# A decoder layer's decode step: layer norm among the attention's last two blocks, small transposes behind the eighth k-step, taps moved forward

## The chip, the cores and the metric

One core of one Trainium2 chip runs the whole program. TensorE (PE) multiplies; VectorE (DVE), ScalarE (ACT) and GpSimd (POOL) compute beside it; SyncE (SP) issues most transfers. The five run their own instruction lists and meet only at semaphores. The metric is the device time of one execution in microseconds. The three timed runs of the kernel before took 1786.88, 1793.38 and 1798.42 us, the median is 1793.38.

## The reference, cut to what matters

A decoder layer on 1024 prompt tokens and 8 sample tokens (1032 rows, `D_MODEL` 1024). The change lies in the parallel head group: sparse attention (8 heads of 64) beside a convolution module (512 channels), both feeding one output projection.

```python
h = rmsnorm(x, lw['norm_mix'])
q, k, v, qi, ki, wi, glu = jnp.split(h @ lw['w_in'], ...)
a = attn_fn(q, k, v, qi, ki, wi)                 # top-256 keys of each row, position bias, softmax
u = glu[..., :D_CONV] * jax.nn.sigmoid(glu[..., D_CONV:])
u_ext = jnp.concatenate([conv_prev, u], axis=1)
c = jax.nn.silu(layernorm(causal_dwconv(u_ext, lw['conv_dw'], lw['conv_db']), ...))   # 31 taps, 512 channels
x = x + jnp.concatenate([a, c], axis=-1) @ lw['w_o']
x = x + mem_attend(rmsnorm(x, ...), ...)         # 256 memory tokens, normed and projected
# then the ConvFFN: up projection, 3 taps, gate, down projection
```

The layer norm runs over the 512 channels of each row.

## The kernel before, in words

Activations lie with channels on the 128 partitions and rows along the free dimension, so a sum over channels is a matmul with a matrix of ones (`norm_sum`, and for the layer norm L2437 for the sums and L2453 for the sums of squares). Large products are made of three passes, high by high and two cross terms of a split of each factor. A weight tile is loaded by SP (`load(j)`, L650, into two buffers, after `w_lo` of tile j−1), split by POOL (L789 `w_hi`, L791 `w_lo`) and used by PE (L2072).

**The start.** PE takes the first column tile of the input projection in eight k-steps for all 1032 rows (`gemm_raw`), while the norm of the input is still being computed. `beside(k)` puts small work behind k-steps: transposes of convolution weights (`cwr`, `fwr`, `cfr`), column sums, and products with a Toeplitz matrix for the position bias (L2101). Behind it come units of the indexer and of the other columns; `mem_between(x)` puts transposes of the memory tokens (`mem_turn`, L2064) behind units 6 and 7. ACT copies each result out of PSUM and squares the tokens; DVE sums the squares (L1486); PE multiplies the sums by ones (L2188).

**The attention.** 64 items, one for each block of 128 queries and head, in order of the blocks. For an item PE makes the logits (L2400 and around), DVE adds bias and mask and takes the maximum (L1761 for the two nearest key blocks, L1765 for the others), ACT takes the exponential, PE transposes it, ACT and DVE copy it, and PE multiplies with the values (L2418). From block 2 on, DVE's add takes its bias from `nb`, which POOL makes by adding the position bias to the selection mask in strips of four heads (L859): two strips a block. DVE waits for the strip at heads 0 and 4 of a block. A strip may be written once the adds of the same half of the block before are done.

**The convolution.** 31 taps for each of four groups of 128 channels. DVE does groups 0 and 1 (124 half-row taps, L1676 and L1679): `TAPS_SAMPLE` counts those in the two parts of the sample's attention, `TAPS_IN` those behind each item of blocks 0 to 7. POOL does groups 2 and 3 (62 taps, a multiply L835 and an add L837): `POOL_FIRST` = 36 before the strips, the others behind strips as `POOL_AFTER_NB` says by block.

**Behind the attention.** The layer norm then runs in three column chunks (`PP`: 264, 384 and 384 rows; CH = 344 elsewhere): sums on PE, `center` on DVE, squares on ACT (L1213), sums of squares on PE, square root on ACT (L1218), reciprocal and `scaled` on DVE (L1703, L1707), Silu and the high part on ACT (L1231, L1235), the low part on DVE (L1713). `first_tiles` multiplies the first two tiles of `w_o`; the other units of the output projection follow (`mid_unit`, L2072), and DVE adds them to `xT` (L1796), which SP loads back for this from DRAM, where it was stored early on (`x_spill`, L733).

Of the kernel before, what the change touches and what calls it, by code (L numbers as in the profile page):

```python
# [257 lines left out]
def build(nc, a, o):  # L258
# [162 lines left out]
    assert r.at - rxz.start <= u_at
    r = rxz.again(lg_at)
    lh = [r.take(f"ln_h{i}", [P, CT, CW3]) for i in range(2)]
    assert r.at - rxz.start <= mid_in
# [464 lines left out]
    def _(act):  # L889
# [47 lines left out]

        def mem_in_turn(i):

            if i == 5:  # L940
                for n in range(4):
                    act.wait_ge(mt_t, n + 1)
                    t, g = divmod(n, 2)
                    act.activation(memT[:, 4 * g:4 * g + 4, t * P:(t + 1) * P],
                                   ps[:, 6 + n % 2, :].rearrange("p (k n) -> p k n", k=4), ACT.Copy).then_inc(mt_c, 1)
# [262 lines left out]
        def ln_square(p):  # L1208
            c = PP[p]
            act.wait_ge(ln_c, p + 1)  # L1210
            if p >= 2:
                act.wait_ge(ln_ss, p - 1)
            act.activation(lq[p % 2][:, :, 0:width(c)], y[:, :, chunk(c)], ACT.Square).then_inc(ln_sq, 1)  # L1213

        def ln_std(p):
            act.wait_ge(ln_ss, p + 1)
            w = width(PP[p])
            act.activation(lr[p][:, 0:w], ps[:, 3 + p, 0:w], ACT.Sqrt, scale=1.0 / DA, bias=eps[:, 1:2]).then_inc(ln_rstd, 1)  # L1218

        act.wait_ge(ones_ok, 2)  # L1220
        ln_square(0)
        ln_square(1)
        ln_std(0)
        ln_square(2)
        ln_std(1)
# [1 line left out]
        for p in range(3):
            w = width(PP[p])
            act.wait_ge(ln_h, p + 1)
            for m in range(CT):  # L1230
                ins = act.activation(lh[p % 2][:, m, 0:w], lh[p % 2][:, m, 0:w], ACT.Silu, scale=vec[:, 44 + m:45 + m],  # L1231
                                     bias=vec[:, 48 + m:49 + m])
            ins.then_inc(ln_act, 1)
            act.wait_ge(ln_act, p + 1)
            act.activation(hh[:, CT:KT, chunk(PP[p])], lh[p % 2][:, :, 0:w], ACT.Copy).then_inc(ln_hi, 1)  # L1235
# [199 lines left out]
    def _(dve):  # L1435
# [248 lines left out]
        def layer_norm():  # L1684
# [5 lines left out]
            ln_tail()  # L1690

        def ln_tail():

            def center(p):
                c = PP[p]
                dve.wait_ge(ln_s, p + 1)
                dve.scalar_tensor_tensor(out=y[:, :, chunk(c)], in0=ps[:, p, 0:width(c)].unsqueeze(1).to_broadcast([P, CT, width(c)]),
                                         scalar=-1.0 / DA, in1=y[:, :, chunk(c)], op0=ALU.mult, op1=ALU.add).then_inc(ln_c, 1)

            def scaled(p):  # L1700
                c, w = PP[p], width(PP[p])
                dve.wait_ge(ln_rstd, p + 1)
                dve.reciprocal(lr[p][:, 0:w], lr[p][:, 0:w]).then_inc(ln_var, 1)  # L1703
                if p >= 2:
                    dve.wait_ge(ln_lo, p - 1)
                dve.wait_ge(ln_var, p + 1)
                dve.tensor_tensor(lh[p % 2][:, :, 0:w], y[:, :, chunk(c)], lr[p][:, 0:w].unsqueeze(1).to_broadcast([P, CT, w]),  # L1707
                                  ALU.mult).then_inc(ln_h, 1)

            def low(p):  # L1710
                c = PP[p]
                dve.wait_ge(ln_hi, p + 1)
# [1103 lines left out]
```

## Time and profile before

| | |
|---|---|
| timed runs | 1786.88, 1793.38, 1798.42 us |
| profiled execution | 1786.44 us, span 1784.6 us, mean granted clock 0.957 |
| PE busy | 1646.4 us (92%) |
| DVE busy | 1116.6 us (63%) |
| ACT busy | 655.4 us (37%) |
| POOL busy | 789.2 us (44%) |

The profile is of one execution. Its page gives busy times and a strip of 40 slices; the trace behind it gives every instruction with its start, its length, its operands by the program's names, and what released it from its wait. The granted clock is the mean share of TensorE's full speed (2.4 GHz): 0.50 means that the stretch ran at the lower level, 1.2 GHz, throughout.

### The profile page before, as it was taken

What the parts mean: (1) busy time and instruction counts of PE and PEld (TensorE: products, weight loads), DVE (VectorE), ACT (ScalarE), POOL (GpSimd) and SP (SyncE); (2) the same over time, 40 slices, a digit from 0 to 9 for tenths busy, and PEclk for the clock granted to TensorE, in tenths of its full rate; (3) what the DMA queues carried; (4) which work ended last, traced back from release to release, by engine and by line L of the source; (5) the groups of instructions that cost most, each with busy time, mean ns of one, the idle gap of its engine ahead of it and who ended that gap; (6) DMA issues with size and microseconds to landing.
All of it is one profiled execution on the core that took longest, in us unless ns stands there. A gap on an engine that the chain in (4) does not pass through costs nothing.

```text
span 1784.6 us, 27443 instructions
## 1 busy us (share of the span) xinstructions
PE 1646.4 (92%) x10024; PEld 1511.8 (85%) x10024; DVE 1116.6 (63%) x1846; ACT 655.4 (37%) x1427; POOL 789.2 (44%) x438
## 2 busy tenths in 40 slices
PE   5689999999888999788998799999999999999998
PEld 5588899898325777578997799999999999999997
DVE  5835799997756788448666844554554553554466
ACT  5435666772215654322344333213213113113123
POOL 1241134235999886086420144434434434434441
PEclk9799999998888999789998899999999999999999
DMA  7121112232750000434330011111111111111112
GB/s 277 59 73 47 48 52 67 61 95 72 220 158 1 1 1 1 131 104 127 89 95 13 24 48 60 48 49 48 48 49 48 37 48 47 48 48 48 48 40 101
DMA packets 150753, 119.59 MB, mean 67 GB/s; under 512 B 11140, under 2 KB 132220, under 8 KB 150354
## 3 DMA queue, kind: packets, MB, share of 16 engines
q1 hardware_dynamic: 140469, 111.15, 20.5%
q10 hardware_dynamic: 10157, 6.67, 1.2%
q8 instruction: 89, 1.46, 0.3%
q14 instruction: 38, 0.31, 0.1%
HBM read 102.46 MB, written 16.00 MB: 66 GB/s over the span
## 4 chain that ended last, share of the span: by engine, by line
PE 58%; issue 5%; DVE 3%; POOL 2%; ACT 2%; DMA 0%; DVEq 0%; POOLq 0%; ACTq 0%
PE ps L2072 45%; PE ps L2064 3%; PE ps L2418 3%; PE ps L2400 3%; PE ps L2706 1%; POOL w_lo L791 1%; PE ps L2437 1%; POOL w_hi L789 1%; DVE c_h L1828 0%; DMA w_raw<-in_w_o 0%; PE ps L2554 0%; PE ps L2453 0%; PE ps L2520 0%; PE ps L2545 0%; PE ps L2498 0%
## 5 line engine op out<-in xcount | busy, mean ns | idle before, releaser
L2072 PE MATMUL ps<-h_hi,w_hi 128*128 128x344 f32 (+3 forms) x1784 | 581.6, 326 | 27.9 <-DVE xT L1796 9.9
L2072 PE MATMUL ps<-h_lo,w_hi 128*128 128x344 f32 (+3 forms) x1784 | 575.1, 322 | 0.0
L2072 PE MATMUL ps<-h_hi,w_lo 128*128 128x344 f32 (+3 forms) x1784 | 575.0, 322 | 0.0
L789 POOL TENSOR_SCALAR w_hi<-w_raw 128x1024 fp32r<-128x1024 f32 (+1 forms) x125 | 140.4, 1123 | 842.8 <-PE ps L2072 707.2
L2072 PEld LDWEIGHTS ps<-h_hi,w_hi 128*128 128x128 f32 (+1 forms) x1784 | 338.5, 190 | 36.8 <-DVE xT L1796 13.5
L791 POOL TENSOR_TENSOR w_lo<-w_raw,w_hi 128x1024 fp32r<-128x1024 f32 (+1 forms) x125 | 336.0, 2688 | 10.4
L2072 PEld LDWEIGHTS ps<-h_lo,w_hi 128*128 128x128 f32 (+1 forms) x1784 | 338.3, 190 | 2.7
L2072 PEld LDWEIGHTS ps<-h_hi,w_lo 128*128 128x128 f32 (+1 forms) x1784 | 338.3, 190 | 0.4
L1999 DVE TENSOR_TENSOR xT<-xT,ps 128x344 f32<-128x344 f32 x240 | 123.0, 513 | 151.2 <-PE ps L2072 150.3
L1980 DVE SCALAR_TENSOR_TENSOR up_conv<-up,fw,up_conv 128x1024 f32<-128x1024 f32 x44 | 61.2, 1392 | 207.4 <-ACT upl L1405 207.4
L2072 PE MATMUL ps<-g_hi,w_hi 128*128 128x344 f32 (+2 forms) x528 | 169.0, 320 | 3.2 <-DVE xT L1999 3.2
L2072 PE MATMUL ps<-g_lo,w_hi 128*128 128x344 f32 (+2 forms) x528 | 169.1, 320 | 0.0
L2072 PE MATMUL ps<-g_hi,w_lo 128*128 128x344 f32 (+2 forms) x528 | 169.0, 320 | 0.0
L1414 ACT ACTIVATE g_hi<-up_conv 128x1032 fp32r<-128x1032 f32 x22 | 23.5, 1067 | 321.4 <-DVE up_conv L1990 316.2
L837 POOL TENSOR_TENSOR conv_sum_p<-conv_sum_p,conv_product_p 128x1024 f32<-128x1024 f32 x58 | 136.7, 2358 | 4.8
L1402 ACT ACTIVATE up<-ps 128x344 f32<-128x344 f32 (+1 forms) x132 | 61.8, 468 | 204.5 <-PE ps L2072 106.0
L2072 PEld LDWEIGHTS ps<-g_hi,w_hi 128*128 128x128 f32 x528 | 99.3, 188 | 3.5 <-DVE xT L1999 3.5
L1618 DVE TENSOR_SCALAR_CACHE_REDUCE hits<-sc,th_cand,th_less 128x768 uint8<-128x768 f32 (+1 forms) x124 | 100.9, 870 | 1.1
L2072 PEld LDWEIGHTS ps<-g_hi,w_lo 128*128 128x128 f32 x528 | 99.3, 188 | 0.0
L2072 PEld LDWEIGHTS ps<-g_lo,w_hi 128*128 128x128 f32 x528 | 99.1, 188 | 0.0
L1679 DVE SCALAR_TENSOR_TENSOR ps<-u,cw,ps 128x512 f32<-128x512 f32 x116 | 87.4, 753 | 1.9
L1403 ACT ACTIVATE up_conv<-ps,fw 128x344 f32<-128x344 f32 (+1 forms) x132 | 85.9, 651 | 0.0
(377 smaller groups left out, 2695.4 us busy)
## 6 DMA issues: line engine op xcount, KB each, us to landing
w_raw<-in_w_up SPq DMA_DIRECT2D x44, 512.0 KB, 3.8
w_raw<-in_w_in SPq DMA_DIRECT2D x24, 512.0 KB, 3.8
w_raw<-in_w_o SPq DMA_DIRECT2D x24, 512.0 KB, 3.8
w_raw<-in_w_down SPq DMA_DIRECT2D x22, 512.0 KB, 3.7
s_k_page<-in_cache_k SPq DMA_DIRECT2D x32, 256.0 KB, 2.9
s_v_pages<-in_cache_v SPq DMA_DIRECT2D x32, 256.0 KB, 3.0
x_spill<-xT SPq DMA_DIRECT2D x1, 4128.0 KB, 13.7
x_tok<-in_x_prompt SPq DMA_DIRECT2D x4, 1024.0 KB, 6.8
```

Of the source, the lines that this page charges most:

```text
L789: pool.tensor_scalar(view(wh), view(wr), 1.0, 0.0, ALU.mult, ALU.add).then_inc(w_hi, 1)
L791: pool.tensor_tensor(view(wl), view(wr), view(wh).bitcast(F32), ALU.subtract).then_inc(w_lo, 1)
L837: self_.link(pool.tensor_tensor(yp[:, 0:w], yp[:, 0:w], yx[:, 0:w], ALU.add))
L1402: act.activation(e[:, 2 + t0:2 + t1], src, ACT.Copy)
L1403: ins = act.activation(y_[:, cols], src, ACT.Identity, scale=fw[:, 2, bass.ds(tile, 1)], bias=fw[:, 3, bass.ds(tile, 1)])
L1618: dve.tensor_scalar(hit(b), srow(b), col(cand, b), col(less, b), ALU.is_ge, ALU.add, accum_out=col(cnt, b)).then_inc(th_cnt, 1)
L1679: dve.scalar_tensor_tensor(out=acc if j else y[:, m, t0:t0 + 512], in0=u[:, m, j + t0:j + t0 + 512], scalar=cw[:, CT * j + m:CT * j + m + ...
L1980: dve.scalar_tensor_tensor(out=y_[:, 0:S], in0=e[:, 1:1 + S], scalar=w(1), in1=y_[:, 0:S], op0=ALU.mult, op1=ALU.add)
L1999: dve.tensor_tensor(xT[:, m, cols], xT[:, m, cols], ps[:, DOWN_BANKS[n % 5], 0:CH], ALU.add).then_inc(res_c, 1)
L2064: return pe.transpose(out, in_, ident[q:q + n, q:q + n])
L2072: mm = pe.matmul(out, view(w)[:, k, m0:m0 + m], x(k), start=(k == 0 and q == 0), stop=(k == ktiles - 1 and q == 2))
L2400: mm = pe.matmul(ps[:, 6 + b % 2, h * DH:(h + 1) * DH], pt[n % 2][:, k, :], v_[:, k, h * DH:(h + 1) * DH], start=(k == 0), stop=(k == b))
```

## The change

Three things. **(1)** In the first column tile, all small transposes, the Toeplitz products and the first eight transposes of memory tokens stand behind the eighth k-step; the second eight go behind unit 6 in place of unit 7. ACT's copies of them move with them. **(2)** The numbers of taps: DVE does 32 in place of 6 in the first part of the sample's attention and none in blocks 6 and 7; POOL's 26 taps behind strips all lie in blocks 2 to 5. **(3)** The layer norm's steps are put behind items 49 to 67 of the attention's loop, all its sums in PSUM bank 5, the scaled values in place in `y`; only the last chunk's squares, variance, scaling and Silu come behind the loop. The squares' buffer `ln_sq` now lies at the start of the region that `xT` is loaded back to, so SP waits for the third sum of squares (`ln_ss`) ahead of those loads.

```diff
-TAPS_SAMPLE, TAPS_IN = (6, 30), (1, 1, 1, 1, 1, 2, 2, 2)
+TAPS_SAMPLE, TAPS_IN = (32, 28), (1, 1, 1, 1, 2, 2, 0, 0)
-POOL_AFTER_NB = {2: 1, 3: 1, 4: 2, 5: 2, 6: 3, 7: 4}
+POOL_AFTER_NB = {2: 2, 3: 3, 4: 4, 5: 4, 6: 0, 7: 0}
...
+    lq = rxz.again().take("ln_sq", [P, CT, T])
...
         load(SLOT_O + 1)
+        sp.wait_ge(ln_ss, 3)
         for p in range(3):
...
# ACT, in the attention's loop
+            if i in (53, 60, 67):
+                ln_square((i - 53) // 7)
+            if i in (58, 64):
+                ln_std((i - 58) // 6)
+            if i == 66:
+                ln_silu(0)
+                act.wait_ge(added, N_ITEMS)
+                ln_hi_part(0)
...
# DVE, in the attention's loop and behind it
+            if i == 49:
+                ln_sample()
+            if i in (52, 59, 65):
+                center((i - 52 + 1) // 7)
+            if i in (56, 63):
+                variance((i - 56) // 7)
+            if i in (59, 66):
+                scaled((i - 59) // 7)
...
-        layer_norm()
+        low_part(0)
+        variance(2)
+        scaled(2)
+        low_part(1)
...
+            if m == 1:
+                low_part(2)
...
# PE, behind the k-steps of the first column tile
+            if k == 7:
                 pe.wait_ge(n_var, 3)
+                pe.wait_ge(par2_in, 16 * 11)
+                tr(ps[:, 7, 64:64 + CW * CT], cwr[:, :])
...
+                for n in range(2):
+                    mem_turn(n)
...
             if x == 6:
-                mem_turn(0)
-                mem_turn(1)
-            if x == 7:
                 mem_turn(2)
                 mem_turn(3)
...
# PE, in the attention's loop and behind it
+            if i in (51, 58, 64):
+                ln_sum((i - 51 + 1) // 7)
+            if i in (55, 62):
+                ln_square_sum((i - 55) // 7)
...
+        ln_square_sum(2)
+        pe.wait_ge(s_lo, 1)
+        for m in range(2):
+            pe.wait_ge(w_lo, SLOT_O + m + 1)
+            first_tiles(m, 0, CT)
```

POOL, from the first strip of block 4 on (`nb` is a strip; a multiply and an add are a tap). Before:

```order
L859 TENSOR_TENSOR nb<-bt,sc 128x1024
L835 TENSOR_SCALAR conv_product_p<-u,cw 128x1024
L837 TENSOR_TENSOR conv_sum_p<-conv_sum_p,conv_product_p 128x1024
L835 TENSOR_SCALAR conv_product_p<-u,cw 128x1024
L837 TENSOR_TENSOR conv_sum_p<-conv_sum_p,conv_product_p 128x1024
L859 TENSOR_TENSOR nb<-bt,sc 128x1024
L835 TENSOR_SCALAR conv_product_p<-u,cw 128x1024
L837 TENSOR_TENSOR conv_sum_p<-conv_sum_p,conv_product_p 128x1024
L835 TENSOR_SCALAR conv_product_p<-u,cw 128x1024
L837 TENSOR_TENSOR conv_sum_p<-conv_sum_p,conv_product_p 128x1024
```

After:

```order
L857 TENSOR_TENSOR nb<-bt,sc 128x1024
L833 TENSOR_SCALAR conv_product_p<-u,cw 128x1024
L835 TENSOR_TENSOR conv_sum_p<-conv_sum_p,conv_product_p 128x1024
L833 TENSOR_SCALAR conv_product_p<-u,cw 128x1024
L835 TENSOR_TENSOR conv_sum_p<-conv_sum_p,conv_product_p 128x1024
L833 TENSOR_SCALAR conv_product_p<-u,cw 128x1024
L835 TENSOR_TENSOR conv_sum_p<-conv_sum_p,conv_product_p 128x1024
L833 TENSOR_SCALAR conv_product_p<-u,cw 128x1024
L835 TENSOR_TENSOR conv_sum_p<-conv_sum_p,conv_product_p 128x1024
L857 TENSOR_TENSOR nb<-bt,sc 128x1024
```

Two taps stood between two strips of block 4; now there are four, and three in the block before it.

PE, at the end of the first column tile. Before, the last k-step is followed by the next Toeplitz products and then the units of the next columns:

```order
L2148 MATMUL ps<-h_hi,w_hi_66 128x344
L2148 MATMUL ps<-h_lo,w_hi_66 128x344
L2148 MATMUL ps<-h_hi,w_lo_68 128x344
L2101 MATMUL ps<-toep,rbx 128x256 x4
L2072 MATMUL ps<-h_hi,w_hi_65 128x344
L2072 MATMUL ps<-h_lo,w_hi_65 128x344
L2072 MATMUL ps<-h_hi,w_lo_67 128x344
```

After, `cwr`, `fwr`, `cfr` (transposes that stood behind k-steps 1 and 6), all eight Toeplitz products and eight transposes of `mem_tok` stand there in a row:

```order
L2162 MATMUL ps<-h_lo,w_hi_66 128x344
L2162 MATMUL ps<-h_hi,w_lo_68 128x344
L2080 MATMUL ps<-ident,cwr 128x124
L2080 MATMUL ps<-ident,fwr 128x44 x4
L2080 MATMUL ps<-ident,cfr 128x88 x8
L2117 MATMUL ps<-toep,rbx 128x256 x8
L2080 MATMUL ps<-ident,mem_tok 128x128 x8
L2088 MATMUL ps<-h_hi,w_hi_65 128x344
L2088 MATMUL ps<-h_lo,w_hi_65 128x344
```

Nothing of theirs is left between the earlier k-steps, and unit 6 is followed by the second eight transposes of `mem_tok` alone.

SP, behind the attention's last transfers, with the semaphores each instruction waits for. Before:

```order
L650 DMA w_raw_63<-in_w_o 128x8x128 [waits w_lo,qk]
L733 DMA xT<-x_spill 128x8x264
L650 DMA w_raw_64<-in_w_o 128x8x128 [waits w_lo]
L733 DMA xT<-x_spill 128x8x384
L650 DMA w_raw_63<-in_w_o 128x8x128 [waits w_lo]
L733 DMA xT<-x_spill 128x8x384
L650 DMA w_raw_64<-in_w_o 128x8x128 [waits w_lo]
```

After:

```order
L647 DMA w_raw_63<-in_w_o 128x8x128 [waits w_lo,qk]
L731 DMA xT<-x_spill 128x8x264 [waits ln_ss]
L647 DMA w_raw_64<-in_w_o 128x8x128 [waits w_lo]
L731 DMA xT<-x_spill 128x8x384
L647 DMA w_raw_63<-in_w_o 128x8x128 [waits w_lo]
L731 DMA xT<-x_spill 128x8x384
L647 DMA w_raw_64<-in_w_o 128x8x128 [waits w_lo]
```

The order is the same; the first load of `xT` now waits for `ln_ss`, and the tiles of `w_o` behind it stand in the same queue.

## Rows read from the trace of the kernel before

**Rows 1.** the page: span; busy time, share, instructions of each engine

```profile
span 1784.6 us, 27443 instructions
PE 1646.4 (92%) x10024; PEld 1511.8 (85%) x10024; DVE 1116.6 (63%) x1846; ACT 655.4 (37%) x1427; POOL 789.2 (44%) x438
```

**Rows 2.** busy time by stretch: start:end, length, engines, PEclk, DMA share, GB/s

```profile
602.00:624.00 22.00, 22.00 (x153) 17.81 (x152) 16.75 (x51) 13.68 (x28) 19.02 (x11) 1.00 0.00 1
624.00:651.00 27.00, 26.54 (x177) 20.57 (x176) 24.10 (x60) 14.43 (x27) 22.43 (x13) 1.00 0.01 2
651.00:683.00 32.00, 31.75 (x202) 23.79 (x201) 27.78 (x62) 15.36 (x27) 29.08 (x17) 1.00 0.00 1
683.00:714.00 31.00, 31.00 (x203) 23.95 (x203) 25.54 (x54) 13.48 (x23) 14.92 (x9) 1.00 0.01 1
714.00:731.00 17.00, 11.43 (x64) 10.29 (x62) 6.37 (x15) 3.03 (x6) 3.40 (x2) 0.63 1.03 330
```

**Rows 3.** POOL from 561 to 717 us by line: busy, mean ns, idle before

```profile
L837 POOL TENSOR_TENSOR conv_sum_p<-conv_sum_p,conv_product_p 128x1024 f32<-128x1024 f32 x26 | 61.6, 2368 | 2.2
L835 POOL TENSOR_SCALAR conv_product_p<-u,cw 128x1024 f32<-128x1024 f32 x26 | 29.1, 1120 | 1.4
L859 POOL TENSOR_TENSOR nb<-bt,sc 128x1024 f32<-128x1024 f32 x12 | 28.4, 2363 | 14.6 <-DVE mx L1765 14.4
```

**Rows 4.** timeline of POOL, DVE: start, length, what, idle before, releaser

```profile
561.67 2.35 POOL L859 TENSOR_TENSOR nb<-bt,sc 128x1024 f32<-128x1024 f32 x1
...
592.61 0.42 DVE L1761 CUSTOM_DVE_ANT_0 logits<-ps,nb 128x256 f32<-128x256 f32 x1 [0.56 <-PE ps L2418]
...
651.84 0.42 DVE L1761 CUSTOM_DVE_ANT_0 logits<-ps,nb 128x256 f32<-128x256 f32 x1
...
713.44 0.42 DVE L1761 CUSTOM_DVE_ANT_0 logits<-ps,nb 128x256 f32<-128x256 f32 x1 [0.79 <-PE ps L2418]
```

**Rows 5.** timeline of PE and DVE at the start

```profile
85.71 1.03 PE L2064 MATMUL ps<-ident,mem_tok 128*128 128x128 f32 x8
...
94.07 3.72 DVE L1486 TENSOR_REDUCE mem_r<-mem_sq 128x256 f32<-128x2048 f32 x1 [9.03 <-ACT mem_sq L947]
...
97.84 1.22 PE L2188 MATMUL ps<-mem_r,ones 128*128 128x256 f32 x2 [2.66 <-DVE mem_r L1486]
```

**Rows 6.** busy time by stretch, the microsecond behind that wait

```profile
99.00:100.00 1.00, 1.00 (x5) 1.00 (x4) 0.86 (x2) 0.00 (x0) 0.00 (x0) 0.50 0.03 9
```

**Rows 7.** timeline of DVE in the sample's attention

```profile
475.10 3.92 DVE L1679 SCALAR_TENSOR_TENSOR ps<-u,cw,ps 128x512 f32<-128x512 f32 x5
...
505.86 0.68 DVE L1557 CUSTOM_DVE_ANT_0 s_logits<-ps,s_adds 64x512 f32<-64x512 f32 x1 [26.83 <-ACT s_adds L1147]
```

**Rows 8.** timeline of PE behind the attention

```profile
727.62 1.11 PE L2064 MATMUL ps<-ident,att 128*128 128x128 f32 x4 [0.84 <-DVE att L1779]
...
744.90 5.32 PE L2453 MATMUL ps<-ln_sq,ones 128*128 128x384 f32 x16
...
767.72 0.59 PE L2072 MATMUL ps<-h_hi,w_hi 128*128 128x264 f32 x1 [5.36 <-DVE xT L1796]
...
777.19 0.36 PE L2072 MATMUL ps<-h_hi,w_hi 128*128 128x264 f32 x1 [0.97 <-POOL w_lo L791]
```

**Rows 9.** timeline of DVE in the layer norm

```profile
748.29 2.55 DVE L1703 RECIPROCAL ln_rstd<-ln_rstd 128x384 f32<-128x384 f32 x1 [2.19 <-ACT ln_rstd L1218]
750.88 1.76 DVE L1707 TENSOR_TENSOR ln_h<-u,ln_rstd 128x1536 f32<-128x1536 f32 x1
```

**Rows 10.** timeline of ACT in the layer norm

```profile
741.13 1.28 ACT L1218 ACT_TABLE_LOAD   x1
742.43 0.48 ACT L1218 ACTIVATE ln_rstd<-ps,eps 128x264 f32<-128x264 f32 x1
```

**Rows 11.** DMA issues, 700 to 800 us: KB of each, median us to landing

```profile
w_raw<-in_w_o SPq DMA_DIRECT2D x11, 512.0 KB, 3.9
...
xT<-x_spill SPq DMA_DIRECT2D x1, 1056.0 KB, 7.3
```

More of the change, by code:

```diff
@@ L417, in build @@
     assert r.at <= rxz.start + lg_at
+    lq = rxz.again().take("ln_sq", [P, CT, T])
     r = rxz.again(sc_at)
-    lq = [r.take(f"ln_sq{i}", [P, CT, CW3]) for i in range(2)]
     lr = [r.take(f"ln_rstd{i}", [P, CW3]) for i in range(3)]
[L421 to L424, printed above, removed]
+    assert r.at - rxz.start <= sc_at + 4 * IDX_AT[6]
     mid_norm = (rz.end - rxz.start - 6 * 4 * CW3) // 32 * 32
@@ L936, in _, with mem_rows @@
         act.dma_start(toep_d, tst[:, :, :].rearrange("p h i -> p (h i)")).then_inc(toep_out, 16)
+        def mem_rows(n):
+            act.wait_ge(mt_t, n + 1)
+            t, g = divmod(n, 2)
+            act.activation(memT[:, 4 * g:4 * g + 4, t * P:(t + 1) * P],
+                           ps[:, 6 + n % 2, :].rearrange("p (k n) -> p k n", k=4), ACT.Copy).then_inc(mt_c, 1)
         def mem_in_turn(i):
+            if i == 2:
+                mem_rows(0)
+                mem_rows(1)
             if i == 5:
[L941 to L945, printed above, removed]
+                mem_rows(2)
+                mem_rows(3)
                 act.wait_ge(mt_c, 4)
@@ L1175, in t0_copy, with ln_square, ln_std, ln_silu @@
                            ACT.Copy).then_inc(t0_c, 1)
+        def ln_square(p):
+            c = PP[p]
+            act.wait_ge(ln_c, p + 1)
+            act.activation(lq[:, :, chunk(c)], y[:, :, chunk(c)], ACT.Square).then_inc(ln_sq, 1)
+        def ln_std(p):
+            w = width(PP[p])
+            act.wait_ge(ln_var, 2 * p + 1)
+            act.activation(lr[p][:, 0:w], lr[p][:, 0:w], ACT.Sqrt).then_inc(ln_rstd, 1)
+        def ln_silu(p):
+            act.wait_ge(ln_h, p + 1)
+            for m in range(CT):
+                ins = act.activation(y[:, m, chunk(PP[p])], y[:, m, chunk(PP[p])], ACT.Silu, scale=vec[:, 44 + m:45 + m],
+                                     bias=vec[:, 48 + m:49 + m])
+            ins.then_inc(ln_act, 1)
+        def ln_hi_part(p):
+            act.wait_ge(ln_act, p + 1)
+            act.activation(hh[:, CT:KT, chunk(PP[p])], y[:, :, chunk(PP[p])], ACT.Copy).then_inc(ln_hi, 1)
         act.wait_ge(qz_0, 1)
@@ L1207, in _ @@
             act.wait_ge(kv_out[r], 64)
[L1208 to L1225, printed above, removed]
-        ln_std(2)
[L1227 to L1235, printed above, removed]
+        ln_std(2)
+        for p in (1, 2):
+            ln_silu(p)
+            ln_hi_part(p)
         def c_square(n, p, m):
@@ L1689, in layer_norm @@
             mm.then_inc(y_ok, 1)
[L1690 to L1712, printed above, removed]
-                dve.tensor_tensor(hl[:, CT:KT, chunk(c)], lh[p % 2][:, :, 0:width(c)], hh[:, CT:KT, chunk(c)].bitcast(F32),
-                                  ALU.subtract).then_inc(ln_lo, 1)
-            dve.wait_ge(y_ok, 1)
-            for p in range(3):
-                center(p)
-            dve.wait_ge(ln_c, 3)
-            scaled(0)
-            scaled(1)
-            low(0)
-            scaled(2)
-            low(1)
-            low(2)
@@ new lines, in center, with variance @@
+        def center(p):
+            c = PP[p]
+            dve.wait_ge(y_ok, 1)
+            dve.wait_ge(ln_s, p + 1)
+            dve.scalar_tensor_tensor(out=y[:, :, chunk(c)], in0=ps[:, 5, 0:width(c)].unsqueeze(1).to_broadcast([P, CT, width(c)]),
+                                     scalar=-1.0 / DA, in1=y[:, :, chunk(c)], op0=ALU.mult, op1=ALU.add).then_inc(ln_c, 1)
+        def variance(p):
+            w = width(PP[p])
+            dve.wait_ge(ln_ss, p + 1)
+            dve.tensor_scalar(lr[p][:, 0:w], ps[:, 5, 0:w], 1.0 / DA, LN_EPS, ALU.mult, ALU.add).then_inc(ln_var, 1)
@@ L2370, in _, with ln_sum, ln_square_sum @@
         mm.then_inc(sv_t, 1)
+        def ln_sum(p):
+            c = PP[p]
+            pe.wait_ge(y_ok, 1)
+            if p:
+                pe.wait_ge(ln_var, 2 * p - 1)
+            for m in range(CT):
+                mm = pe.matmul(ps[:, 5, 0:width(c)], ones[:, :], y[:, m, chunk(c)], start=(m == 0), stop=(m == CT - 1))
+            mm.then_inc(ln_s, 1)
+        def ln_square_sum(p):
+            c = PP[p]
+            pe.wait_ge(ln_sq, p + 1)
+            for m in range(CT):
+                mm = pe.matmul(ps[:, 5, 0:width(c)], ones[:, :], lq[:, m, chunk(c)], start=(m == 0), stop=(m == CT - 1))
+            mm.then_inc(ln_ss, 1)
         pe.wait_ge(s_att, 1)
@@ L2431, in _ @@
         pe.wait_ge(t1_c, N_LATE)
-        pe.wait_ge(p_conv, 1)
-        pe.wait_ge(y_ok, 1)
-        for p in range(3):
-            c = PP[p]
-            for m in range(CT):
-                mm = pe.matmul(ps[:, p, 0:width(c)], ones[:, :], y[:, m, chunk(c)], start=(m == 0), stop=(m == CT - 1))
-            mm.then_inc(ln_s, 1)
         def first_tiles(m, k0, k1):
```

72 lines of the change are left out of this document (35 added, 37 removed).

## The prediction

> **What bounds the kernel now.** The page's engine shares come first [rows 1]: PE is busy 92% of the span, so time is saved only where PE waits, or where it runs slowly. The change touches four places; each is read from its own stage.
>
> The table of stretches comes next [rows 2]. In attention blocks 4 to 7 (602 to 714 us) PE is busy throughout at a granted clock of 1.00: PE sets the pace there, DVE and POOL follow. Behind the attention, from 714 us, PE is busy 11.43 of 17.00 us at a clock of 0.63.
>
> Third, POOL in blocks 2 to 7 [rows 3, 4]. It adds the position bias to the selection mask in 12 strips (`nb`), one for every four items, and fits 26 convolution taps in between. Its strips are *early* in the kernel before: 14.6 us of idle time stand before them, nearly all until DVE frees the buffer. That slack is what the change spends.
>
> Last, the start [rows 5] and the stretch between the last item and the output projection [rows 8 to 10].
>
> **A. The start.** PE waits 2.66 us for the row sums of the memory tokens; DVE's reduction (94.07, 3.72 us long) ends last [rows 5]. Eight transposes of memory tokens at 85.71 stand between weight units now; the change puts them into the idle time after the first column tile, and the second eight move one unit forward. The reduction then ends before PE arrives at its result, and the matmul comes where the unit before it ends: 97.84 becomes 94.2, so −3.6 (it holds the 2.66 us of wait and 0.8 to 1.0 of transposes). Right behind the old wait, PE ran at 0.50 [rows 6], the lower level, for about 3 us; half of that is lost, so −1.5. Sum −5.1. Bounds: 0, if the index search on DVE, which also feeds on this stage, does not move; −6.6, if all of the 3 us is given back. I take −5.1, since the search on DVE and the sample's phase behind it take their inputs from PE's units here, and move along. The transposes behind the eighth k-step and the Toeplitz products cost nothing: PE is idle there until DVE's norm of the next rows is ready; without that cover they would cost 2 to 3 us, eight transposes being 1.03 [rows 5].
>
> **B. DVE's taps.** 26 taps more go into the first part of the sample's attention. One takes 3.92/5 = 0.784 us, together 20.4, and DVE idles 26.83 us there, waiting for ACT's `s_adds` [rows 7]: free. If that cover were gone, all 20.4 would be paid. Two fewer in the second part save at most 1.6, which I don't count. Blocks 6 and 7 lose two taps an item on DVE, but PE is the full engine there [rows 2]: nothing.
>
> **C. POOL's taps.** All 26 taps now lie in blocks 2 to 5: two, three, four, four behind each strip. A tap is 1.120 + 2.368, with gaps and semaphores 3.665 apart in the timeline; a strip is 2.36, 2.34 in step [rows 3, 4]. POOL starts strip one at 561.67 [rows 4]. The strip for block 6 is its ninth: 561.67 + 8 × 2.34 + 26 × 3.665 + 2.37 = 678.05. DVE's add of the first item of block 6 (item 48) starts at 651.84 before [rows 4] and needs that strip: +26.2. The same follows group by group: in blocks 4 and 5 a strip with four taps is 2.34 + 4 × 3.665 = 17.0 us, while PE needs 22.00/2 = 11.0 and 27.00/2 = 13.5 us for its four items [rows 2]. Item 28 is the first that is late: its strip, the fourth, ends at 561.67 + 3 × 2.34 + 7 × 3.665 + 2.37 = 596.7, against an add at 592.61 before [rows 4]. From there on DVE waits for `nb`, with its copies and adds of all later items queued behind the wait, and PE's next products behind those. The items queued on DVE behind such a wait restart at once, and PE catches up within the two buffered products: −1.0. Bounds: 0 (strips not late; no row speaks for that) to +31, if other waits no longer overlap.
>
> **D. Layer norm inside the loop.** PE gets 16 passes of 264 columns and 16 of 384 before the last item. By 5.32/16 = 0.33 us a pass of 384 [rows 8], 0.23 for 264: 1.8 + 1.8 + 2.6 + 2.6 = +8.7 in a stretch where PE is full. At item 59 DVE does a centering (about 1.8), a reciprocal of 264 columns (2.55 × 264/384 = 1.8) and a scaling (1.76 × 264/384 = 1.2) in a row [rows 9]: 4.8 us, of which about 2 fit beside PE; PE stalls for 3. The clock after this wait costs +1.5 (0 to 5), as behind the wait at 97.84 [rows 5, 6]. ACT gets four more table loads, 742.43 − 741.13 = 1.3 us each to its next instruction [rows 10]; they cost nothing beside PE, since ACT is busy 15.36 of 32.00 and 13.48 of 31.00 us in blocks 6 and 7 [rows 2]. The Trainium skill, "ScalarE: Activation LUTs", section "What ACT_TABLE_LOAD costs", counts a drain with each load, some 2.7 us in all; the row shows half of it, and by the page up to 2.8 us more would show if both returns to Exp fell on the path. The last item's add moves by 26.2 − 1.0 + 8.7 + 3.0 + 1.5 = **+38.4**.
>
> **E. From the last add to the fifth unit of the output projection.** Before: 713.44 to 777.19, 63.75 us [rows 4, 8]. After the change:
> - To the end of the last attention transposes 727.62 + 1.11 − 713.44 = 15.3 [rows 8], plus 1.5 for DVE's center, reciprocal and scaling around items 65 and 66 (0 to 6): 16.8.
> - The third sum of squares, 8 passes: 2.66 at full clock, 5.32 at half. I take 4.8, since the clock is 0.63 there [rows 2].
> - Now SP's wait. The squares lie where `xT` is to be loaded, so SP holds the three `xT` loads until that sum is done, and *behind them in its queue* the weight tiles three and four. The first of them, 1056 KB, takes 7.3 us to land, a tile alone 3.9 [rows 11]; together I take 8, between 7.3 (side by side) and 11.2 (one after the other). POOL's split of the tile takes about as long as one tap does there, a multiply and an add of the same shape, 3.7 [rows 3], and 0.8 go to the steps in between, somewhat less than the wait of 0.97 on `w_lo` at 777.19 [rows 8]: 8 + 3.7 + 0.8 = 12.5 (11 to 16) until unit three.
> - From unit three to unit five 777.19 − 767.72 = 9.5 as before [rows 8]; behind it POOL's splits set the pace of the units in both.
>
> Together 16.8 + 4.8 + 12.5 + 9.5 = 43.6 instead of 63.75: **−20.1**. The first two units and the normalisation's rest lie beside the loads.
>
> **Sum.** −5.1 + 38.4 − 20.1 = +13.2. To this comes the restart of PE at item 48, after the longest wait of C, at half clock for 3 us as at 99 us [rows 6], +1.5 (0 to 5): **+14.7**. The profiled execution took 1786.44 (span 1784.6 [rows 1]); the middle of the four known executions is 1790.1, the median of the three timed runs 1793.4. 1786.4 + 14.7 = 1801.1; on the middle of the four, **1805**, 0.8% slower. A measurement here can tell about 1%, 18 us, from no change.
>
> **The rivals.**
> - *R1, POOL's lag does not decide.* Then C falls away (−26.7 with its clock): 1805 − 26.7 = 1778. For it: only that 14.6 us of slack stand before the strips. Against it: 26 × 3.665 is plain arithmetic on POOL alone. Chance 0.08.
> - *R2, slower than the forecast: in blocks 4 and 5 the clock falls and PE becomes the bound.* With DVE waiting 3 to 6 us per group for `nb`, PE idles each time. Where PE's groups ran wholly at 1.2 GHz they would take 22 and 27 us against POOL's 17.0: 2 × 5 + 2 × 10 = +30; half of it +15 gives 1820. It decides once the slow stretch of a group exceeds 12 us in block 4 (11 + x/2 = 17) or 7 in block 5. For it: PE ran at half speed for 3 us after a wait of 2.66 [rows 6], and at 0.63 over 17 us behind the attention [rows 2]. Against it: POOL's pace hides the first 7 us. The Trainium skill, "TensorE: Matmul & The Clock Gate", section "HAM oscillation — how this bites in real kernels", describes just this, every tile behind a wait starting at the low rate; the row at 99 us agrees with it. Chance 0.20.
> - *R3, short waits leave the clock, and E's loads come earlier or side by side*: +3 less for clock and −5 for the tail: 1797. Chance 0.12.
>
> **How the numbers follow.** The forecast, POOL's lag with a modest clock loss, has 0.60; its own range is 1794 to 1816 (bounds of A, D and E together). 1787 to 1824 leaves out R1 and the upper half of R2, about 0.2. Slower by over 1% (above 1808): 0.38 of the forecast and 0.85 of R2, 0.40. Faster by over 1% (under 1772): part of R1 and a little of what is unknown, 0.05. Within: 0.55.
>
> **What would show it.** POOL without idle time from 561 to about 672 (678 less A), item 48's add at its end, DVE's waits there released by `nb` from item 28 on, and PE gaps of several us per group in blocks 3 to 5. No wait of 2.66 at about 93. Four square and sum groups of PE among the items, 8.7 us. SP's `xT` load issued only after the third sum of squares; unit five of the projection some 13 later than before. Wrong would be: strips early in block 5 (R1), a clock near 0.5 in blocks 4 and 5 with POOL idle (R2), or a fifth unit under 775.

## The result, and the profile after

The changed kernel took 1816.64 us (median of three runs, 1815.08 to 1818.66) against 1793.38 before: ratio 1.0115, interval 1.0082 to 1.0149. In a later set of runs (e9), beside before at 1798.41, it took 1811.39: ratio 1.0083, interval 1.0052 to 1.0113. The forecast was 1805, 0.8% slower, with a range of 1787 to 1824. The profiled execution of the changed kernel took 1816.64 us.

Head of the page of the changed kernel, answering to [rows 1]:

```profile
span 1814.0 us, 27452 instructions
PE 1664.2 (92%) x10024; PEld 1528.8 (84%) x10024; DVE 1126.3 (62%) x1849; ACT 659.5 (36%) x1431; POOL 782.8 (43%) x438
```

The engine shares hardly move; they could not tell where the 29 us between the two profiles went. Busy time by stretch does, answering to [rows 2] (columns as there):

```profile
584.00:602.00 18.00, 13.34 (x76) 9.64 (x75) 9.94 (x32) 8.65 (x19) 17.21 (x11) 0.90 0.01 1
602.00:624.00 22.00, 21.15 (x126) 16.03 (x125) 14.14 (x38) 11.38 (x24) 21.11 (x12) 0.92 0.00 1
624.00:651.00 27.00, 19.08 (x112) 15.04 (x110) 18.43 (x48) 9.18 (x19) 25.95 (x15) 0.87 0.00 1
651.00:683.00 32.00, 27.23 (x151) 21.31 (x151) 20.11 (x48) 12.47 (x24) 27.86 (x16) 0.84 0.00 1
683.00:714.00 31.00, 31.00 (x197) 24.54 (x196) 16.16 (x43) 14.54 (x25) 4.74 (x2) 1.00 0.00 1
```

From 584 to 683 us PE is no longer full, and until its tenth strip ends at 680 us POOL nearly is (its gaps are the 0.1 us between instructions). POOL's lines from 561 to 680 us, answering to [rows 3], show the same: 0.6 us of idle time stand before these ten strips, where 14.6 stood before the twelve.

```profile
L835 POOL TENSOR_TENSOR conv_sum_p<-conv_sum_p,conv_product_p 128x1024 f32<-128x1024 f32 x26 | 61.4, 2360 | 2.2
L833 POOL TENSOR_SCALAR conv_product_p<-u,cw 128x1024 f32<-128x1024 f32 x26 | 29.2, 1124 | 1.8
L857 POOL TENSOR_TENSOR nb<-bt,sc 128x1024 f32<-128x1024 f32 x10 | 23.5, 2356 | 0.6
```

DVE's adds of items 28, 44, 46, 48 and 63, in the timeline of DVE ([rows 4] has items 28, 48 and 63):

```profile
596.71 0.42 DVE L1764 CUSTOM_DVE_ANT_0 logits<-ps,nb 128x256 f32<-128x256 f32 x1 [5.04 <-POOL nb L857]
...
660.93 0.42 DVE L1764 CUSTOM_DVE_ANT_0 logits<-ps,nb 128x256 f32<-128x256 f32 x1 [4.43 <-POOL nb L857]
...
671.95 0.42 DVE L1764 CUSTOM_DVE_ANT_0 logits<-ps,nb 128x256 f32<-128x256 f32 x1 [2.13 <-PE ps L2446]
...
679.61 0.41 DVE L1764 CUSTOM_DVE_ANT_0 logits<-ps,nb 128x256 f32<-128x256 f32 x1
...
752.19 0.42 DVE L1764 CUSTOM_DVE_ANT_0 logits<-ps,nb 128x256 f32<-128x256 f32 x1 [1.03 <-PE ps L2446]
```

Item 28 waits 5.04 us for POOL, as the arithmetic said (596.7). Item 48 does not wait for POOL: its strip, the ninth, ends at 677.6, 2.0 us ahead of the add. Item 44 is the last that waits for POOL, 4.43 us. PE, idle for 4.42 us behind it, runs at the lower clock when it starts again, and item 46 waits for PE:

```profile
664.00:673.00 9.00, 8.49 (x33) 7.17 (x34) 4.74 (x12) 1.71 (x4) 8.46 (x7) 0.50 0.01 2
```

The chain of waits between 560 and 700 us gives POOL's three lines 39.0, 17.7 and 13.5% of the time.

Where the 29.4 us between the two spans lie, by anchors of the two traces (u9: DVE adds the ninth unit of the output projection, the first 384 wide; co: it adds the first unit of the cross attention's output):

```
                               before    changed   difference
start to item 0                546.40     546.08       -0.3
item 0 to item 48              105.44     133.53      +28.1
item 48 to item 63              61.60      72.58      +11.0
item 63 to u9                   83.26      66.92      -16.3
u9 to co                       143.68     150.44       +6.8
co to the end                  844.22     844.45       +0.2
```

The last but one row is code that the change does not touch. Most of it is the clock in the cross attention, first of before, then of the changed kernel, at the same work:

```profile
912.00:920.00 8.00, 8.00 (x56) 6.84 (x56) 6.70 (x13) 4.54 (x13) 0.00 (x0) 0.78 0.40 125
920.00:930.00 10.00, 10.00 (x61) 9.42 (x61) 4.07 (x12) 2.67 (x10) 0.09 (x1) 0.83 0.01 2
```

```profile
936.40:944.40 8.00, 8.00 (x38) 6.85 (x37) 6.56 (x13) 4.36 (x13) 0.00 (x0) 0.50 0.41 122
944.40:954.40 10.00, 10.00 (x47) 10.00 (x47) 2.35 (x8) 1.93 (x8) 0.00 (x0) 0.54 0.01 2
```

PE is busy throughout in both; the granted clock differs. By these rows the lower level lasted some 7 us in before and 17 in the changed kernel, and half of the 10 us between them, an estimate of 5, was lost. In nine other profiles of these kernels the stretch took 146.6 to 155.2 us, so before's 143.68 was a favourable execution (1786.44 us; its median beside the experiments was 1796 to 1799). That is in part why the profiles differ by 29.4 us and the timed medians by 13 to 23.

### The profile page after: what moved, and what is told of

Its sections match the earlier page's. It is cut to its first block, busy times and chain, and to the rows that moved or that the text cites. A ratio compares the mean times of both kernels' runs of the same rounds, so it can differ in the third digit from the quotient of the medians.

```text
span 1814.0 us, 27452 instructions
## 1 busy us (share of the span) xinstructions
PE 1664.2 (92%) x10024; PEld 1528.8 (84%) x10024; DVE 1126.3 (62%) x1849; ACT 659.5 (36%) x1431; POOL 782.8 (43%) x438
## 4 chain that ended last, share of the span: by engine, by line
PE 60%; DVE 14%; POOL 14%; issue 7%; ACT 2%; DMA 2%; DVEq 0%; SPq 0%; ACTq 0%; POOLq 0%
PE ps L2088 48%; POOL conv_sum_p L835 7%; DVE hits L1629 4%; POOL conv_product_p L833 4%; PE ps L2080 3%; PE ps L2428 2%; POOL w_lo L789 1%; PE ps L2446 1%; PE ps L2724 1%; DMA w_raw<-in_w_o 1%; POOL nb L857 1%; DVE th_cand L1625 1%; DVE th_keep L1632 1%; PE ps L2228 1%; DVE h_lo L1477 1%
## 5 line engine op out<-in xcount | busy, mean ns | idle before, releaser
L789 POOL TENSOR_TENSOR w_lo<-w_raw,w_hi 128x1024 fp32r<-128x1024 f32 (+1 forms) x125 | 330.5, 2644 | 10.4
L1996 DVE SCALAR_TENSOR_TENSOR up_conv<-up,fw,up_conv 128x1024 f32<-128x1024 f32 x44 | 69.3, 1575 | 205.8 <-ACT upl L1416 205.8
```

The lines of the kernel that those rows point to most:

```text
L789: pool.tensor_tensor(view(wl), view(wr), view(wh).bitcast(F32), ALU.subtract).then_inc(w_lo, 1)
L1996: dve.scalar_tensor_tensor(out=y_[:, 0:S], in0=e[:, 1:1 + S], scalar=w(1), in1=y_[:, 0:S], op0=ALU.mult, op1=ALU.add)
```

## The experiments

Each is compared with the kernel before on the same chip.

**e1: part 1 alone.** The edit is the first part of the diff (the small transposes and `mem_turn` behind `k == 7`, ACT's copies with them), nothing else.

> The kernel before with part 1 of the change alone (small transposes behind the eighth k-step). Theory A, the wait of 2.66 us for the memory tokens' sums goes and nothing comes in its place: 3 to 5 us faster, about 1786, and the first item's add at 541 to 543 us instead of 546.4. Rival: without the small transposes between the k-steps PE starts the first column sums at the lower clock, DVE's norm chain ends later and gives it back: 0 +- 2 us, unit 6 some 1.5 to 3 us later than 80.39.

Measured: 1788.13 us against 1796.23, ratio 0.9962 (0.9944 to 0.9980), so 3.6 to 10 us faster. PE and DVE of e1 at the memory tokens, answering to [rows 5]:

```profile
80.70 0.62 PE L2080 MATMUL ps<-h_hi,w_hi 128*128 128x344 f32 x1 [1.93 <-DVE qi_split L1515]
...
89.68 3.84 DVE L1494 TENSOR_REDUCE mem_r<-mem_sq 128x256 f32<-128x2048 f32 x1 [4.15 <-ACT mem_sq L955]
...
94.41 0.59 PE L2192 MATMUL ps<-mem_r,ones 128*128 128x256 f32 x2
```

The reduction ends 0.9 us before PE comes to its result: no wait stands before 94.41, which was 97.84. The stretches behind it are at 1.00 where before had 0.50. At DVE's first low part of the index keys the lead is 130.27 − 125.76 = 4.5 us, at item 0 3.0 (543.40, just past the 541 to 543 expected). Theory A held in the wait and in the clock behind it. Where the rest of the timed gain lies is not shown: item 0 itself comes at 543.4 to 548.2 in the nine profiles with this start, at 546.40 and 549.38 in the two with the old one (before and e2). Unit 6 starts at 80.70, later by 0.3 only. In the changed kernel's own profile it starts 2.9 us later than before; of these 1.4 lie ahead of the first k-step, and most of the rest in the first four column sums, which ran at a granted clock of 0.50 there and took 2.66 us. They took as long in e7 and e9, 1.4 to 1.6 us in the other six profiles with this start, and 1.5 and 1.75 with the old one. So what the rival describes does occur, in three executions of nine; whether the new start brings it is open.

**e2: the numbers of taps alone.**

```diff
-TAPS_SAMPLE, TAPS_IN = (6, 30), (1, 1, 1, 1, 1, 2, 2, 2)
+TAPS_SAMPLE, TAPS_IN = (32, 28), (1, 1, 1, 1, 2, 2, 0, 0)
-POOL_AFTER_NB = {2: 1, 3: 1, 4: 2, 5: 2, 6: 3, 7: 4}
+POOL_AFTER_NB = {2: 2, 3: 3, 4: 4, 5: 4, 6: 0, 7: 0}
```

> The kernel before with the new numbers of taps alone (layer norm behind the attention, start as before). Theory C, POOL's lag decides: item 48's add at 678 to 680 us instead of 651.8, blocks 6 and 7 no faster for having no taps, so 26 to 28 us slower, about 1817. Rival, DVE's lighter blocks 6 and 7 or the layer norm's earlier inputs give back half: 10 to 15 us slower.

Measured: 1811.59 against 1796.23, ratio 1.0084 (1.0058 to 1.0111). Item 48's add:

```profile
680.83 0.41 DVE L1761 CUSTOM_DVE_ANT_0 logits<-ps,nb 128x256 f32<-128x256 f32 x1
```

From item 0 to item 48 it takes 131.45 us, +26.0; blocks 6 and 7 take 61.06 (61.60 before), so the taps taken from them bring 0.5 there. The 26 come out as 15 in the timed runs: 4.4 us return behind the attention (78.89 from item 63 to u9, against 83.26), before's profile was a favourable one, and e2's was 5 us slower than its median. The 4.4 come from the last items. DVE has no taps ahead of its copies there, PE waits for a copy 0.88 us instead of 1.71, and the products behind this wait run at full speed, where before's ran at half (first before, then e2):

```profile
717.73 0.63 PE L2064 MATMUL ps<-ident,logits 128*128 128x128 f32 x4 [1.71 <-DVE probsT L1745]
718.19 3.22 PE L2400 MATMUL ps<-v,probsT 128*128 128x64 f32 x16
```

```profile
745.34 0.63 PE L2064 MATMUL ps<-ident,logits 128*128 128x128 f32 x4 [0.88 <-DVE probsT L1745]
745.81 1.90 PE L2400 MATMUL ps<-v,probsT 128*128 128x64 f32 x16
```

The place was forecast right; the total lies at about the upper end of what the rival expected, which had DVE's lighter blocks give part of it back.

**e3: the changed kernel without POOL's taps behind the strips** (its convolution lacks 25 taps).

```diff
-                for _ in range(POOL_AFTER_NB[b]):
-                    tap_step(n)
-                    n += 1
...
+                if b == 5 and h0 == 4:
+                    tap_step(2 * CW - 1)
```

> The changed kernel, but POOL leaves out 25 of its 26 taps behind the strips (that part of the convolution is missing). Theory C: no strip is late, item 48's add at 650 to 653 us, 25 to 29 us faster than the changed kernel, about 1789. Rival, the layer norm inside the loop and the clock cost the time: less than 12 us faster, above 1804.

Measured: 1786.33, ratio 0.9955 (0.9934 to 0.9975) to before; the changed kernel's two ratios lie 23 to 29 us above that. POOL's strips from 561 to 720 us are idle-bound again:

```profile
L857 POOL TENSOR_TENSOR nb<-bt,sc 128x1024 f32<-128x1024 f32 x12 | 28.3, 2360 | 96.8 <-DVE mx L1765 96.7
```

Item 0 to item 48 takes 107.63 us. POOL's lag is the cost of the change, and the rival falls. The 2.2 us left over 105.44 are another matter (e8). Item 48's add comes at 655.86, not at the 650 to 653 expected, since item 0 is 1.8 us later than in before and the 2.2 are added. Against e1, which has the same start and the old layer norm (1788.13), the gain is 1.8 us. Nor do the profiles give more to the moved layer norm: from item 48 to u9 e3 takes 139.76 us, where e1 takes 144.80, but e2, with the old layer norm and the new taps, 139.94.

**e4: a weight tile ahead of SP's wait.**

```diff
         load(SLOT_O + 1)
+        load(SLOT_O + 2)
         sp.wait_ge(ln_ss, 3)
...
-                load(SLOT_O + 2 + p)
+                load(SLOT_O + 3 + p)
```

> The changed kernel, but SP issues the third tile of w_o ahead of its wait for the third sum of squares, and each later tile one place earlier. If that tile, queued behind the wait, sets the third unit: third unit at about 31 us after the last item's add instead of 34.4, fifth unit 3 to 6 us earlier, about 1812. If the load of xT itself sets it: third unit at most 1 us earlier, time the same within 1 us.

Measured: 1809.15, ratio 1.0071 (1.0049 to 1.0093). From item 63 to u9 it takes 60.80 us, against 66.92 in the changed kernel's first profile and 64.53 in its second (e9). The third unit starts 31.9 us after the last add, not 34.4, and now waits for DVE's addition to `xT`:

```profile
783.01 0.59 PE L2089 MATMUL ps<-h_hi,w_hi 128*128 128x264 f32 x1 [5.58 <-DVE xT L1811]
```

So the first expectation held: the queued tile cost the third unit 2.5 us (34.4 in both profiles of the changed kernel), the fifth unit starts 4.1 us earlier (3.7 against e9), and u9 comes 3.7 to 6.1 us earlier. What holds the third unit now is the addition, which e5 traces further. The whole gains less than that: from item 48 to item 63 this execution takes 75.85 us instead of 72.58, with the same lists there (e6 shows why).

**e5: SP does not wait.**

```diff
+    lq2 = r.take("ln_sq2", [P, CT, CW3])          # in the scores' region, behind ln_rstd
...
-        sp.wait_ge(ln_ss, 3)
+        sp.wait_ge(ln_ss, 2)
```

> The changed kernel, but the third chunk's squares lie in the scores' region, which is free by then, so SP waits only for the second sum of squares, done long before. Theory E, SP's wait and the tiles queued behind it set the tail: xT's load is issued at the second weight tile's (about the last item's add) instead of 21 us later, and the eight units of the first chunk end 6 to 9 us earlier than in the changed kernel (69 to 72 us after the last add, against 71.6 + 5 for the ninth unit's sum now); about 1809. Rival, the third sum of squares ahead of the first two tiles on PE sets the tail: less than 3 us.

Measured: 1807.24 against 1798.93, ratio 1.0058 (1.0037 to 1.0078). SP's queue in the changed kernel, then in e5:

```profile
752.19 0.39 SPq L647 DMA_DIRECT2D w_raw<-in_w_o  x1
773.46 0.64 SPq L731 DMA_DIRECT2D xT<-x_spill  x1
774.15 0.64 SPq L647 DMA_DIRECT2D w_raw<-in_w_o  x1
```

```profile
752.33 0.39 SPq L649 DMA_DIRECT2D w_raw<-in_w_o  x1
752.77 0.64 SPq L733 DMA_DIRECT2D xT<-x_spill  x1
753.47 0.64 SPq L649 DMA_DIRECT2D w_raw<-in_w_o  x1
```

The load goes out 20.7 us earlier, yet u9 comes only 4.1 to 6.5 us earlier after item 63 (60.39 against 64.53 and 66.92), about the same as by e4's order. (The 71.6 in the expectation was the tenth unit; counted so, it is 65.05.) The third unit still starts 32.0 us after the last add, waiting 5.58 us for DVE's addition to `xT`. In DVE's timeline of e5 the addition follows the layer norm with hardly a gap:

```profile
778.07 2.04 DVE L1722 TENSOR_TENSOR u<-u,ln_rstd 128x1536 f32<-128x1536 f32 x1
780.82 3.12 DVE L1729 TENSOR_TENSOR h_lo<-u,h_hi 128x1536 fp32r<-128x1536 f32 x1 [0.71 <-ACT h_hi L1204]
783.87 0.76 DVE L1812 TENSOR_TENSOR xT<-xT,ps 128x264 f32<-128x264 f32 x2
```

SP's wait cost 4 to 6 us of the tail; behind it stands DVE's list, the third chunk's scaling and the second's low part ahead of the additions.

**e6: three quarters of the layer norm's sums left out, on e3.**

```diff
-            for m in range(CT):
-                mm = pe.matmul(ps[:, 5, ...], ones[:, :], ..., start=(m == 0), stop=(m == CT - 1))
+            for m in range(1):
+                mm = pe.matmul(ps[:, 5, ...], ones[:, :], ..., start=(m == 0), stop=True)
```

> The kernel of e3 (25 POOL taps left out), and each layer norm sum takes one of its four groups of channels (three quarters of the sums are missing too). Theory D, PE's passes are paid in full in blocks 6 and 7: item 48 to item 63 takes 74.2 - 0.75 x 8.7 = 67.6 us, and what is left over the 61.6 us of before, some 6, are DVE's and ACT's steps among the items. Rival, DVE's steps hold the items and PE's passes hide beside them: 72 us or more.

Measured: 1777.71, ratio 0.9899 (0.9854 to 0.9943, two runs). The time from one item's add to the next, worked out from the traces (the other items of 48 to 62 agree within 0.3 us in all four):

```
item      e1     e3     e6   changed
  51    3.79   5.57   4.23      5.56
  55    4.00   5.78   4.45      5.78
  58    4.33   6.91   4.98      6.91
  59    4.33   6.69   6.69      6.69
  60    4.33   6.44   7.98      4.79
  62    4.33   6.91   4.98      6.91
```

Items 51, 55, 58 and 62 are those with a sum on PE. They are longer by 1.77, 1.78, 2.58 and 2.58 us in the changed kernel, together 8.7, and 6.5 of it goes when three quarters of the passes go: PE's passes are paid in full. Item 59 is longer by 2.36 for DVE's centering, reciprocal and scaling. Their rows in the changed kernel:

```profile
730.45 1.75 DVE L1706 SCALAR_TENSOR_TENSOR u<-ps,u 128x1536 f32<-128x1536 f32 x1
732.12 1.79 DVE L1717 RECIPROCAL ln_rstd<-ln_rstd 128x264 f32<-128x264 f32 x1
733.95 1.26 DVE L1720 TENSOR_TENSOR u<-u,ln_rstd 128x1056 f32<-128x1056 f32 x1
```

Item 60 differs between e3, e6 and the changed kernel, by up to 3.2 us, with the same list of instructions there. The granted clock decides it. In all of them PE waits 2.62 us at the end of item 59 for DVE's copy behind those three steps. Behind this wait the clock is 1.00 in both profiles of the changed kernel, and 0.50 for some us in e3, e4, e5 and e6. The changed kernel, then e4, where item 60 takes 8.04 us:

```profile
735.95:741.95 6.00, 6.00 (x44) 5.00 (x44) 4.12 (x11) 3.78 (x5) 0.00 (x0) 1.00 0.01 3
```

```profile
733.30:739.30 6.00, 6.00 (x18) 3.83 (x18) 1.01 (x2) 2.13 (x3) 0.00 (x0) 0.50 0.00 0
```

In e5 it takes 7.87. In e6 it makes the total 69.17 us instead of 67.6.

**e7: a version built on this.** Start as in e1; POOL's 26 taps spread so that no strip is late; the layer norm seven items later, its second and third chunk behind item 63; their squares in the scores' region.

```diff
-POOL_AFTER_NB = {2: 2, 3: 3, 4: 4, 5: 4, 6: 0, 7: 0}
+POOL_AFTER_NB = (2, 2, 1, 2, 3, 2, 3, 3, 4, 4, 0, 0)      # one number for each strip
...
-        sp.wait_ge(ln_ss, 3)
+        sp.wait_ge(ln_ss, 1)
...
# DVE, the other engines accordingly
-            if i == 49:
+            if i == 56:
                 ln_sample()
...
```

> A version built on what was seen: part 1 of the change as it is; POOL's 26 taps spread 2, 2, 1, 2, 3, 2, 3, 3, 4, 4 behind its first ten strips, so that by POOL's pace no strip is late (the last tap ends by about item 56); the layer norm seven items later, its second and third chunk behind item 63; the squares of those two in the scores' region, so that SP does not wait. If POOL's lag is the whole cost of the taps: item 48's add at 648 to 651 us, item 48 to item 63 in 65 to 68 us, the ninth unit's sum 60 to 64 us after the last add: 15 to 22 us faster than before, about 1776. If the layer norm's steps in and behind the last items are worth no more than before: within 5 us of the start alone (e1), about 1788.

Measured: 1779.21 against 1798.93, ratio 0.9911 (0.9884 to 0.9938): 19.7 us under before by the medians, as expected, and well under the changed kernel. POOL's strips in e7, from 555 to 717 us, and item 48:

```profile
L859 POOL TENSOR_TENSOR nb<-bt,sc 128x1024 f32<-128x1024 f32 x12 | 28.3, 2362 | 0.8
```

```profile
653.45 0.42 DVE L1772 CUSTOM_DVE_ANT_0 logits<-ps,nb 128x256 f32<-128x256 f32 x1
```

POOL is as full as in the changed kernel, 0.8 us idle before 12 strips, and yet item 48 is reached in 107.62 us instead of 133.53: the same 26 taps, only later. The add comes at 653.45, not at the 648 to 651 expected; 2.2 us of that are e8's matter. Item 48 to item 63 takes 64.55. The tail, 66.91 us to u9, missed the 60 to 64 expected. From item 48 to u9 it is 131.46 us, against 144.85 in before. The new taps alone gave 4.9 of these 13.4 (e2, 139.94); the other 8.5 came with the layer norm's new place and SP's earlier loads, which were not tried apart.

**e8: three edits more, on e7.** One DVE tap per item in block 4 as before (`TAPS_IN` = 1, 1, 1, 1, 1, 2, 1, 0); PE takes the first tile of `w_o` whole before the second; the third sum of squares comes behind both, and ACT's and DVE's steps that use it move along.

> The version of e7 with three edits: PE takes the first tile of w_o whole before the second (POOL's split of the third tile waits for it), the third sum of squares comes behind both, and DVE's taps go 1, 1, 1, 1, 1, 2, 1, 0 per item, so that block 4 has one again. If POOL's wait for the first tile set the third unit in e7: first unit 384 wide ends 62 to 64 us after the last add instead of 66.9, and item 0 to item 48 takes 105.4 instead of 107.6: 4 to 7 us faster than e7, about 1774. Rival, DVE's layer norm steps hold the units: within 2 us of e7.

Measured: 1781.15 against 1798.41, ratio 0.9909 (0.9885 to 0.9933), the same as e7. Item 0 to item 48 takes 105.45 us: the 2.2 us belonged to the second tap per item in block 4. The tail is 65.77 us, 1.1 less; the rival was right about it, the fifth unit waits 3.17 us for an addition that stands behind the third chunk's scaling on DVE. The 3.3 us gained in these two stretches do not show in the total; in this profile the start and the cross attention took longer (548.06 against 545.83, 154.10 against 150.49).

**e9: the changed kernel again.**

> The changed kernel as it is, once more. If the 2.9 us lost before unit 6 and the 6.8 us lost in the cross attention are the clock's chance and not the change's: unit 6 again near 80.5 us, or later only where the first k-step already is, and the stretch from the ninth unit to the cross attention's output 144 to 149 us instead of 150.4; the ratio to before 1.008 to 1.015. If they belong to the change: both as in the first profile.

Measured: 1811.39, ratio 1.0083 (1.0052 to 1.0113). Item 0 to item 48 takes 133.53 us and item 48 to item 63 72.58, both to the hundredth as in the first profile. Unit 6 starts at 82.16, with the first k-step at 25.25 (24.59 before, 26.02 in the first profile); the cross attention's stretch takes 147.12. From item 63 to u9 it is 64.53 instead of 66.92. So the cross attention came as expected; unit 6 did not, being 1.8 us later than before with the first k-step only 0.7 later; the first column sums ran at 0.50 again (e1). The attention agrees in these two profiles, but not in all: e4 and e5 have the same lists up to item 63 and took 131.86 and 128.41 us to item 48 and 75.85 and 75.84 from there to item 63. What repeats everywhere is POOL's own pace: its ninth strip starts 113.6 to 113.7 us after its first in the changed kernel's two profiles, e2, e4 and e5.

## Why the prediction was right

The mechanism was right, and the time lay in the stated range. 1816.64 is 11.6 us above the forecast and just above the 1794 to 1816 given for the leading mechanism; e9's 1811.39 is inside. Profile against profile, +14.7 was forecast and +29.4 measured. Of the 14.7 between them, 4.8 are A's gain, 3.8 the tail and 6.8 the cross attention; C and D together came out 0.8 under their forecast. By term:

- **A**, −5.1: e1 shows 4.5 at 130 us, with the wait and the low clock behind it gone, and 3.0 at item 0; 1.5 is lost on the way through the search and the sample's phase. The change's own profile hides the gain (−0.3): its first k-step came 1.4 us later, before any instruction of the change, and its first column sums ran at a lower clock.
- **B**, taps at no cost: DVE's idle time before the sample's logits fell from 26.83 [rows 7] to 6.23 us, by 20.6. But the taps of block 4, from one an item to two, were not looked at: 2.2 us (e7 against e8), hidden behind POOL in the changed kernel. And the lighter lists of blocks 6 and 7, put at nothing, are worth 4.9 us from item 48 to u9 (e2, 139.94 against 144.85), most of it behind the last item. The changed kernel takes 139.50 there, 137.11 in e9. So the new taps without the moved layer norm bring nearly what D and E brought together; by these two profiles the move adds 0.4 to 2.8 us.
- **C**, +26.7 with its clock term: +28.1. The ninth strip's end was forecast at 678.05; it follows a sum that ends at 675.3 and ends at 677.6. e2 (+26.0) and e3 (back to 107.63) show that POOL's taps cost this, and the arithmetic on POOL alone gives all but the last 2.0 us of item 48's delay. Those are PE's: the −1.0 for catching up did not come, and the restart at half clock, put behind item 48 with +1.5, came behind item 44's wait. DVE then waits 2.13 us for PE at item 46 and 0.86 at item 47, and goes from there to item 48 without a pause. Behind the ninth strip's end item 48 comes 2.0 us later in e9 too, 0.7 and 0.8 us in e4 and e5.
- **D**, 13.2: 11.0. The passes are 8.7 as forecast, the burst at item 59 2.36 instead of 3.0; the clock term of 1.5 was not there, PE's granted clock being 1.00 behind the wait of item 59. That was this kernel's chance in two profiles: in e3 to e6 the clock fell there, and it cost 1.65 to 3.25 us, inside the 0 to 5 stated. (D's own quotients for the passes add up to 9.0, not 8.7.)
- **E**, −20.1 to the fifth unit: it started at 797.13, 44.94 us after the last add, so −18.8. PE's rows behind the attention, answering to [rows 8]:

```profile
767.87 1.11 PE L2080 MATMUL ps<-ident,att 128*128 128x128 f32 x4 [4.69 <-DVE att L1782]
768.78 4.65 PE L2398 MATMUL ps<-ln_sq,ones 128*128 128x384 f32 x8
786.56 0.56 PE L2088 MATMUL ps<-h_hi,w_hi 128*128 128x264 f32 x1 [7.32 <-POOL w_lo L789]
...
797.13 0.36 PE L2088 MATMUL ps<-h_hi,w_hi 128*128 128x264 f32 x1 [2.25 <-POOL w_lo L789]
```

The steps were 16.8, 4.65 (0.2 of it beside the transposes), 13.1 and 10.6 against 16.8, 4.8, 12.5 and 9.5. By u9 the gain was 16.3, in e9 18.7: the tiles that SP sends late keep POOL waiting for two units more, 1.80 and 1.71 us in the first profile and 1.40 and 0.81 in e9, which I had put at POOL's own pace.

Of the rivals, R1 fell with e3. R2 had its condition in part: the clock was 0.84 to 0.92 from 584 to 683 us, while PE waited. R2 put the point where PE becomes the bound of a group in block 5 at 7 us of low clock. Only the last group of block 5 is shown to pass it, with 9 us at 0.50 (664 to 673 us), and item 48 then came 2.0 us behind POOL's strip. In the groups before, POOL's pace covered the loss. So a small part of R2's price was paid, not its 15 to 30 us. The Trainium skill, "TensorE: Matmul & The Clock Gate", section "HAM oscillation — how this bites in real kernels", describes the fall behind waits; the row at 664 us agrees. Of the table loads, "ScalarE: Activation LUTs" of the Trainium skill, section "What ACT_TABLE_LOAD costs", gives 2.7 us with its drain; here the square root follows 1.29 us after the start of its load, half of that, and the measurement decides:

```profile
758.81 1.28 ACT L1191 ACT_TABLE_LOAD   x1
760.10 0.52 ACT L1191 ACTIVATE ln_rstd<-ln_rstd 128x384 f32<-128x384 f32 x1
```

What I judged too narrowly was the base. The sum stood against one execution that was among the fastest of its kernel; correcting it to the middle of four runs took back 3.7 us, and the medians of the later runs say 10 to 12. On the median beside e9, +14.7 gives 1813.1 against 1811.39 measured; on the one beside the first result, 1808.1 against 1816.64. That the sum comes so near in e9 is partly luck, since no profile shows where before's median execution loses those 10 to 12 us.

## What to carry to other kernels

An engine that is busy 43% of the span can set the pace for a hundred microseconds: add up its list between two points that another engine must meet, and compare each due time with the due time of its user. The same 26 taps of POOL cost 26 us up to item 48 in one order and nothing in another (e7, with DVE's 2.2 us taken off), so spread filler work by the slack before each deadline instead of moving it as early as it will go. And when a buffer is laid over one that a queue reloads, count what stands behind the new wait in that queue.
